# Token blocks of a two-block transformer kernel moved within SBUF: the first one to four of each stage at 0 to 48 bytes, the rest at 64

## The chip, the cores and the metric

One Trainium2 chip, one core. The metric is the device time of one execution in microseconds, from three runs of the kernel before, beside which one execution was taken with the hardware profiler.

## What is computed

The reference chains two transformer blocks over 256 tokens of width 2048, in fp32. The first one is a mixer (latent attention with a top-k choice of keys, block attention, two sigmoid gates), a cross attention to 256 memory rows, and a SwiGLU, with a layer norm behind each. The second one has a modulated norm, an mLSTM beside a Fourier mixing, and a gated feed-forward with a depthwise convolution. Nearly all of the work is products of the tokens with weights that are each used once:

```python
proj = x @ w_in                       # 2048 -> 9552 columns, split into q, c_kv, q_idx, ..., ga, gb
merged = g_a * (o_a @ w_o_dsa) + g_b * (o_b @ w_o_moba);  y = merged @ w_out
q = (x @ w_q);  k, v = jnp.split(mem @ w_kv, 2, axis=-1)
g, u = jnp.split(x @ w_in, 2, axis=-1);  y = (silu(g) * u) @ w_out      # 2048 -> 11264 -> 2048
```

## The kernel before, in words

**Operands.** Each fp32 value is split into a part hi, rounded to fp32r (the type in which PE makes one pass), and the rest lo; a product is hi·hi + hi·lo + lo·hi, three matmuls. The weights come as one stream of 438 tiles of 1 MB, 128 x 2048 each, over SP's queue into four buffers `raw`. ScalarE writes the hi part of each half tile into `whi` (line 478), VectorE the lo part into `wlo` (line 867); there are four half-tile buffers of each. PE waits for `lo_ready` once a half tile and counts `weights_used` when it is done with it, which frees the buffer for ScalarE.

**Tokens.** In six stages (`transpose_rows(n, ...)`, n = 0 to 5) the current activations are transposed on PE into PSUM (line 1422) and written as 16 blocks of 128 x 256 into `xhi` (ScalarE, lines 485 and 503) and `xlo` (VectorE, line 886), two blocks with each instruction. Stage 0 is the memory rows, 1 the tokens of the mixer, 2 those of the memory queries, 3 those of the first up projection (`up1`), 4 those of the mLSTM and Fourier products, 5 those of the second up projection (`up2`).

**Products.** `product` works off one half tile. In form T (line 1449) the stationary operand is a 128x128 piece of the weights and the moving one a block of 256 tokens: `for m` over four pieces and `for n` over the three pairs give 12 matmuls a block. In form N (line 1453) the stationary operand is half a block, the moving one 512 columns of weights (336 in one case). `chunk` goes over the 16 blocks once, 4 tiles and 192 matmuls of form T, for 512 output columns; PE's order is the order of the calls. The loops: `k_mem` one chunk (stage 0, form T), `v_mem` (N), `latent` (N), `q_idx` two chunks (T), `v_moba` two (N), `w_uk`/`w_uv`, `qk` six chunks (T), `gate_a` four chunks (T) with attention between their half tiles, `gates` twelve (T; four chunks of 16 blocks from x, eight short ones from `ohi`/`olo`), all stage 1; `q_mem` one chunk (stage 2); `up1` 22 chunks in a loop of 11 turns (stage 3); `lstm_gates`, `lstm_q`, `lstm_k` (T), `lstm_v` (N), `lstm_o` (T) and `fourier` (N) (stage 4), the last two with the heads' work between half tiles; `up2` 22 chunks (stage 5). Row-major products (`wide`, line 1488: output, down and memory projections) have the tokens stationary (`shi`/`slo`, `dhi`/`dlo`) and 512 columns of weights moving.

**Where things lie.** In this text the position of an operand is its byte offset in a partition, counted from the grid of 1024 bytes on which `whi` and `wlo` lie (at_shi lies on it too). Pieces of weights start at multiples of 512. SHIFT puts all blocks of `xhi` at 64, APART those of `xlo` at 64 + 256; `ohi`, `olo`, `ckhi` and `cklo` are at 64, and `shi`, `slo`, `dhi` and `dlo` at 0:

```python
        at_shi = place[0]
        place[0] += SHIFT
        at_xhi = place[0]
        xhi = sb("xhi", [P, KT, S], F32R)
        place[0] += APART
        at_xlo = place[0]
        xlo = sb("xlo", [P, KT, S], F32R)
```

Of the kernel before, what the change touches and what calls it, by code (L numbers as in the profile page):

```python
# [104 lines left out]
def two_blocks(nc, x, mem, stream, w_ada, cols, rows, ln_g, ln_b, norm_f, c_row, gate_bias, dft, out):  # L105
    with ExitStack() as ctx:
# [351 lines left out]
        def _(act):  # L458
# [22 lines left out]
            def x_upper(n):  # L481

                for b in range(8):
                    act.wait_ge(xT_done, 8 * n + b + 1)
                    act.activation(xhi[:, 2 * b:2 * b + 2].rearrange("p k t -> p (k t)"), ps[:, b], ACT.Copy)\
                       .then_inc(xhi_ready, 1)

            def x_upper_modulated(n, shift):

                act.wait_ge(mod_ready, n - 3)  # L490
                for b in range(8):
                    if b % 2 == 0:
# [10 lines left out]
                    act.activation(xhi[:, 2 * b:2 * b + 2].rearrange("p k t -> p (k t)"), modulated[:, b % 2], ACT.Copy)\  # L503
# [353 lines left out]
        def _(dve):  # L857
# [12 lines left out]
            def x_rest(n, src=None, shift=None):  # L870

                for b in range(8):
                    if src is not None and b % 2 == 0:
                        odd = b + 1
                        dve.wait_ge(xT_done, 8 * n + odd + 1)
                        if b >= 2:
                            dve.wait_ge(xlo_ready, 8 * n + b)
                        for f in range(2):
                            k = 2 * odd + f
                            ins = dve.tensor_scalar(modulated[:, 1, S * f:S * f + S], ps[:, odd, S * f:S * f + S],  # L880
                                                    scale_col[:, k:k + 1], mod[:, shift + k:shift + k + 1], ALU.mult, ALU.add)
# [527 lines left out]
        def _(pe):  # L1409
            def transpose_rows(n, src, ready=None, counts=None):  # L1410
# [3 lines left out]
                for t in range(T):  # L1414
                    for b in range(8):
# [41 lines left out]
            def chunk(g0, c, form, left=(xhi, xlo), tiles=4, k0=0, i=None, per=0, chunks=0, fresh=None, beside=None):  # L1457


                bank_pair(c, i, chunks)  # L1460
# [46 lines left out]

            pe.wait_ge(built, 6)
            transpose_rows(0, mem_nat, mem_landed, (16, 16))
            chunk(AT["k_mem"], CH["k_mem"], "T", fresh=0)  # L1510
            chunk(AT["v_mem"], CH["v_mem"], "N")
            pe.wait_ge(x_landed, 16)
            for c in (CH["k_mem"], CH["v_mem"]):
                pe.wait_ge(pair_read[c % 2], reads(c))
            transpose_rows(1, res)
            g, c = AT["latent"], CH["latent"]
            for n in range(6):
                product(g + n // 2, n % 2, c, "N", (xhi, xlo), 3 * n, min(3, KT - 3 * n), LATENT + IDX_DIM + IDX_HEADS, n == 0,
                        n == 5, fresh=1)
            g, c = AT["q_idx"], CH["q_idx"]  # L1520
            bank_pair(c)
            for s in range(4):
                for half in range(2):
                    product(g + s, half, c, "T", (xhi, xlo), 4 * s + 2 * half, 2, 512, s == 0 and half == 0, s == 3 and half == 1)
                if s == 2:

                    pe.wait_ge(ck_ready, 2)
# [8 lines left out]
            chunk(g + 4, c + 1, "T")  # L1536
            g, c = AT["v_moba"], CH["v_moba"]
            pe.wait_ge(cklo_ready, 1)
            pe.wait_ge(ki_ready, 1)
            for s in range(8):  # L1540
# [10 lines left out]
                        if t == T - 1:  # L1551
                            ins.then_inc(idx_done, 1)
                for half in range(2):
                    product(g + s, half, c + s // 4, "N", (xhi, xlo), 4 * (s % 4) + 2 * half, 2, 512, s % 4 == 0 and half == 0,
                            s % 4 == 3 and half == 1)
            for name, form in (("w_uk", "T"), ("w_uv", "N")):
                for half in range(2):
                    bank_pair(CH[name] + half)
                    product(AT[name], half, CH[name] + half, form, (ckhi, cklo), 0, 2, 512, True, True)
            with pe.Fori(0, 3) as i:  # L1560
                for q in range(2):
                    chunk(AT["qk"] + 4 * q, CH["qk"] + q, "T", i=i, per=8, chunks=1)


            pe.wait_ge(idx_relu, IDX_HEADS)
# [1 line left out]
            with pe.Fori(0, 2) as i:  # L1567
                for q in range(4):
# [1 line left out]
                    if q % 2 == 0:  # L1570
                        bank_pair(c, i, 1)
                    for n in range(4):
                        product(g0 + 2 * q + n // 2, n % 2, c, "T", (xhi, xlo), 8 * (q % 2) + 2 * n, 2, 512, q % 2 == 0 and n == 0,
                                q % 2 == 1 and n == 3, i, 8)
                        if n == 0:
                            pe.wait_ge(qv_ready, at(4 * q + 4, i, 16))
# [24 lines left out]
            with pe.Fori(0, 2) as i:  # L1601
                for unit in range(2):
                    g, c = g0 + 8 * unit, c0 + 3 * unit
                    chunk(g, c, "T", (ohi, olo), 2, 0, i, 16, 3)
                    chunk(g + 2, c + 1, "T", i=i, per=16, chunks=3)
                    chunk(g + 6, c + 2, "T", (ohi, olo), 2, 8, i, 16, 3)
# [3 lines left out]
            chunk(AT["q_mem"], CH["q_mem"], "T", fresh=2)  # L1610


            c = CH["q_mem"]
# [24 lines left out]
            transpose_rows(3, res, res_ready, (4, 5, 6))  # L1638
            with pe.Fori(0, FC) as i:
                for q in range(2):  # L1640
                    chunk(AT["up1"] + 4 * q, CH["up1"] + q, "T", i=i, per=8, chunks=1, fresh=3 if q == 0 else None)
            wide("down1", FC, (dhi, dlo[0]), (CH["up1"] + 2 * FC - 2, CH["up1"] + 2 * FC - 1))

            pe.wait_ge(sq_ready, 8)
            transpose_rows(4, xn, xn_ready, (1, 2, 2))
            g, c = AT["lstm_gates"], CH["lstm_gates"]
            for half in range(2):
                product(g, half, c, "T", (xhi, xlo), 8 * half, 8, P, half == 0, half == 1, fresh=4)
            chunk(AT["lstm_q"], CH["lstm_q"], "T")
            chunk(AT["lstm_k"], CH["lstm_k"], "T")  # L1650
            chunk(AT["lstm_v"], CH["lstm_v"], "N")
            chunk(AT["lstm_v"] + 4, CH["lstm_v"] + 1, "N")

            def gate_columns():

# [54 lines left out]

            for n in range(4):
                name, form = ("lstm_o", "T") if n < 2 else ("fourier", "N")
                chunk(AT[name] + 4 * (n % 2), CH[name] + n % 2, form, beside=heads_beside(n))


            def f_tokens(h):
# [44 lines left out]
            pe.wait_ge(sq_ready, 10)  # L1761
            transpose_rows(5, xn, xn_ready, (3, 4, 4))
            for q in range(2):
                chunk(AT["up2"] + 4 * q, CH["up2"] + q, "T", fresh=5 if q == 0 else None)
            gate_rows(1)
            with pe.Fori(0, FC - 1) as i:
                for q in range(2):
                    chunk(AT["up2"] + 8 + 4 * q, CH["up2"] + 2 + q, "T", i=i, per=8, chunks=1)
# [101 lines left out]
```

## Time and profile before

| | us |
|---|---|
| median of 3 runs | 2692.74 (2692.53 to 2694.37) |
| profiled execution, its own time | 2693.34 |
| its span, first to last instruction | 2691.7 |
| mean granted TensorE clock | 0.984 |

The page gives busy times by engine and the chain of work that ended last; the chain in order of time lists that chain's pieces, where consecutive matmuls of a line are one piece with their count; the timeline gives the start of each instruction. In the page's busy times a matmul's record, some 280 ns for 256 columns, overlaps the next one's, so the distance of starts tells the rate.

### The profile page before, as it was taken

To read this page: it belongs to the slowest core of one execution; us is meant where nothing else is said; L and a number is where in the kernel's file an instruction comes from. 1 tells how busy PE (TensorE), PEld (TensorE's weight loads), DVE (VectorE), ACT (ScalarE), POOL (GpSimd) and SP (SyncE) were. 2 spreads that over 40 slices of the span, in tenths; PEclk is the share of its full clock that TensorE was granted. 3 is DMA by queue.
4 is the path that set the end of the run, shared out by engine and by line. 5 is a ranking of instruction groups with operands and counts; after the bars stand their busy time and mean duration, and the time that the engine had idled before them with its cause. 6 is when DMAs were issued, how large, how long until landed. Compare 5 with 4: busy or idle time off the path is not lost.

```text
span 2691.7 us, 46200 instructions
## 1 busy us (share of the span) xinstructions
PE 2588.6 (96%) x18094; PEld 2416.8 (90%) x18094; DVE 1649.6 (61%) x1911; ACT 1253.4 (47%) x1513; POOL 87.1 (3%) x141
## 2 busy tenths in 40 slices
PE   7999999999889999999999979999899999999997
PEld 7979999999779999999988868978799999997885
DVE  3555466456758777767777764555656565655555
ACT  3454465444454444444444454434445555554443
POOL 0000000000101000000000010000000000000000
PEclk9999999999999999999999989999899999999998
DMA  7445534557646888888877725425355555555552
GB/s 272 175 154 195 184 138 156 188 216 280 253 157 266 313 335 314 336 311 336 338 291 293 277 110 188 156 95 187 125 175 186 186 187 187 187 187 187 187 197 99
DMA packets 79993, 579.04 MB, mean 215 GB/s; under 512 B 8880, under 2 KB 9008, under 8 KB 9776
## 3 DMA queue, kind: packets, MB, share of 16 engines
q1 hardware_dynamic: 64208, 465.60, 47.0%
q0 software_dynamic: 14000, 101.46, 9.8%
q10 hardware_dynamic: 1712, 10.95, 1.1%
q8 instruction: 53, 0.87, 0.1%
q14 instruction: 20, 0.16, 0.0%
HBM read 575.87 MB, written 2.10 MB: 215 GB/s over the span
## 4 chain that ended last, share of the span: by engine, by line
PE 95%; DVE 2%; issue 1%; POOL 1%; ACT 1%; DMA 0%; DVEq 0%; ACTq 0%; POOLq 0%; SPq 0%
PE ps L1449 59%; PE ps L1488 25%; PE ps L1453 7%; POOL small L401 1%; PE ps L1686 0%; DVE res L1118 0%; PE ps L1422 0%; DMA mem_nat<-in_mem 0%; DVE xlo L886 0%; DVE xn L1147 0%; PE ps L1549 0%; PE ps L1720 0%; PE ps L1752 0%; PE ps L1731 0%; PE ps L1582 0%
## 5 line engine op out<-in xcount | busy, mean ns | idle before, releaser
L867 DVE TENSOR_TENSOR wlo<-raw,whi 128x1024 fp32r<-128x1024 f32 x876 | 1059.0, 1224 | 824.1 <-ACT whi L478 819.4
L478 ACT ACTIVATE whi<-raw 128x1024 fp32r<-128x1024 f32 x876 | 917.3, 1060 | 1072.2 <-PE ps L1449 646.9
L1449 PE MATMUL ps<-xhi,whi 128*128 128x256 f32 x4240 | 1191.1, 281 | 17.1 <-DVE wlo L867 8.2
L1449 PE MATMUL ps<-xhi,wlo 128*128 128x256 f32 x4240 | 1188.4, 280 | 0.0
L1449 PE MATMUL ps<-xlo,whi 128*128 128x256 f32 x4240 | 1187.7, 280 | 0.0
L1449 PEld LDWEIGHTS ps<-xhi,whi 128*128 128x128 f32 x4240 | 798.8, 188 | 18.8 <-issue 11.6
L1449 PEld LDWEIGHTS ps<-xlo,whi 128*128 128x128 f32 x4240 | 800.1, 189 | 0.4
L1449 PEld LDWEIGHTS ps<-xhi,wlo 128*128 128x128 f32 x4240 | 798.7, 188 | 0.0
L1488 PE MATMUL ps<-whi,dhi 128*128 128x512 f32 x704 | 217.7, 391 | 4.1 <-DVE conv L1368 4.1
L893 DVE SCALAR_TENSOR_TENSOR ada<-ada,cb 128x2048 f32<-128x2048 f32 x96 | 219.3, 2285 | 0.0
L1488 PE MATMUL ps<-wlo,dhi 128*128 128x512 f32 x704 | 217.7, 390 | 0.0
L1488 PE MATMUL ps<-whi,dlo 128*128 128x512 f32 x704 | 217.3, 390 | 0.0
L1488 PEld LDWEIGHTS ps<-whi,dhi 128*128 128x128 f32 x704 | 132.4, 188 | 31.8 <-issue 4.5
L1488 PEld LDWEIGHTS ps<-wlo,dhi 128*128 128x128 f32 x704 | 132.7, 189 | 27.8
L1488 PEld LDWEIGHTS ps<-whi,dlo 128*128 128x128 f32 x704 | 132.7, 189 | 27.7
L1453 PE MATMUL ps<-whi,xhi 128*128 128x512 f32 (+1 forms) x256 | 100.3, 392 | 0.5 <-DVE xlo L886 0.5
L1453 PE MATMUL ps<-wlo,xhi 128*128 128x512 f32 (+1 forms) x256 | 98.6, 385 | 0.0
L1453 PE MATMUL ps<-whi,xlo 128*128 128x512 f32 (+1 forms) x256 | 98.6, 385 | 0.0
L1488 PE MATMUL ps<-whi,shi 128*128 128x512 f32 x288 | 89.4, 392 | 5.0 <-DVE slo L1050 3.1
L1488 PE MATMUL ps<-wlo,shi 128*128 128x512 f32 x288 | 89.5, 392 | 0.0
L1488 PE MATMUL ps<-whi,slo 128*128 128x512 f32 x288 | 89.2, 391 | 0.0
L1368 DVE SCALAR_TENSOR_TENSOR conv<-ps,col,conv 128x255 f32<-128x255 f32 x176 | 72.7, 476 | 18.9 <-ACT conv L817 18.8
(256 smaller groups left out, 1771.7 us busy)
## 6 DMA issues: line engine op xcount, KB each, us to landing
raw<-in_stream SPq DMA_DIRECT2D x438, 1024.0 KB, 4.8
ada<-in_w_ada POOLq DMA_DIRECT2D x96, 1024.0 KB, 6.7
gamma<-in_ln_g ACTq DMA_DIRECT2D x3, 1024.0 KB, 7.0
beta<-in_ln_b ACTq DMA_DIRECT2D x3, 1024.0 KB, 11.0
mem_nat<-in_mem SPq DMA_DIRECT2D x2, 1024.0 KB, 7.6
res<-in_x SPq DMA_DIRECT2D x1, 2048.0 KB, 21.4
res<-in_x ACTq DMA_DIRECT2D x1, 2048.0 KB, 9.8
out<-xn SPq DMA_DIRECT2D x4, 512.0 KB, 2.7
```

Of the source, the lines that this page charges most:

```text
L401: pool.tensor_tensor(rstd(n, 0, w), var(n, 0, w), expo[:, 0:w], ALU.pow).then_inc(rstd_ready, 1)
L478: act.activation(whi[:, h % 4], raw[g % 4][:, 1024 * half:1024 * half + 1024], ACT.Copy)\
L867: dve.tensor_tensor(wlo[:, h % 4], raw[g % 4][:, 1024 * half:1024 * half + 1024], whi[:, h % 4].bitcast(F32), ALU.subtract).then_inc(lo_re ...
L893: dve.scalar_tensor_tensor(out=ada[slot][:], in0=ada[slot][:], scalar=1.0, in1=cb[:], op0=ALU.mult, op1=ALU.mult, accum_out=mod[:, bass.ds ...
L1368: ins = dve.scalar_tensor_tensor(out=conv[:, q, S * m + to:S * m + to + S - 1], in0=bank[:, S * m + fro:S * m + fro + S - 1], scalar=col[: ...
L1449: ins = pe.matmul(o, w[:, k, P * m:P * m + P], a[:, kt], start=begins and n == 0 and m % 2 == 0, stop=ends and n == 2, skip_group_check=True)
L1453: ins = pe.matmul(o, a[:, kt, P * m:P * m + P], w[:, k, :], start=begins and n == 0, stop=ends and n == 2, skip_group_check=True)
L1488: ins = pe.matmul(ps[:, 4 * t + 2 * half + n], a[:, s, P * t:P * t + P], w[:, h % 4, 512 * n:512 * n + 512], start=first and a is hi and w ...
```

## The change

The tensors `xhi` and `xlo` start at at_shi and at at_shi + 16384 + 256, each 64 bytes longer, and each block gets a skew of its own: block kt of stage n lies at 1024·kt + SKEW[n][min(kt, last)] bytes. So in stages 0, 2 and 4 the blocks 0 to 3 lie at 0, 16, 32 and 48, in stage 1 block 0 at 48, in stage 3 block 0 at 0, in stage 5 blocks 0 and 1 at 0 and 48, and all other blocks at 64. What follows in SBUF stays where it was, except the scratch tensors that share these bytes (`gate_row`, `gamma` and `beta`, 64 bytes lower). The calls of `product` and `chunk` name the stage with `tokens(n)`, or `blocks_in(hi, lo)` for tensors without skew; line 503 is changed as line 485 is.

```diff
 SHIFT = 64
 APART = 256

+SKEW = [(0, 16, 32, 48, 64), (48, 64), (0, 16, 32, 48, 64), (0, 64), (0, 16, 32, 48, 64), (0, 48, 64)]
+
+def skew(n, kt):
+    return SKEW[n][min(kt, len(SKEW[n]) - 1)] // 4
+
+def block_of(x, n, kt):
+    first = S * kt + skew(n, kt)
+    return x[:, first:first + S]
+
+def blocks_of(x, n, b):
+    first, step = 2 * b * S + skew(n, 2 * b), S + skew(n, 2 * b + 1) - skew(n, 2 * b)
+    return x[:, first:first + 2 * step].rearrange("p (k t) -> p k t", k=2)[:, :, 0:S]
...
         at_shi = place[0]
-        place[0] += SHIFT
         at_xhi = place[0]
-        xhi = sb("xhi", [P, KT, S], F32R)
-        place[0] += APART
-        at_xlo = place[0]
-        xlo = sb("xlo", [P, KT, S], F32R)
+        xhi = sb("xhi", [P, KT * S + SHIFT // 4], F32R)
+        at_xlo = at_xhi + 4 * KT * S + APART
+        place[0] = at_xlo
+        xlo = sb("xlo", [P, KT * S + SHIFT // 4], F32R)
...
-                    act.activation(xhi[:, 2 * b:2 * b + 2].rearrange("p k t -> p (k t)"), ps[:, b], ACT.Copy)\
+                    act.activation(blocks_of(xhi, n, b), ps[:, b].rearrange("p (k t) -> p k t", k=2), ACT.Copy)\
                        .then_inc(xhi_ready, 1)
...
-                    hi = xhi[:, 2 * b:2 * b + 2].rearrange("p k t -> p (k t)")
-                    lo = xlo[:, 2 * b:2 * b + 2].rearrange("p k t -> p (k t)")
-                    dve.tensor_tensor(lo, ps[:, b] if src is None else src[:, b % 2], hi.bitcast(F32), ALU.subtract)\
+                    full = ps[:, b] if src is None else src[:, b % 2]
+                    dve.tensor_tensor(blocks_of(xlo, n, b), full.rearrange("p (k t) -> p k t", k=2),
+                                      blocks_of(xhi, n, b).bitcast(F32), ALU.subtract)\
                        .then_inc(xlo_ready, 1)
...
+            def tokens(n):
+                return (lambda kt: block_of(xhi, n, kt)), (lambda kt: block_of(xlo, n, kt))
+
+            def blocks_in(hi, lo):
+                return (lambda kt: hi[:, kt]), (lambda kt: lo[:, kt])
...
-                                ins = pe.matmul(o, w[:, k, P * m:P * m + P], a[:, kt], start=begins and n == 0 and m % 2 == 0,
+                                ins = pe.matmul(o, w[:, k, P * m:P * m + P], a(kt), start=begins and n == 0 and m % 2 == 0,
                                                 stop=ends and n == 2, skip_group_check=True)
...
-                                ins = pe.matmul(o, a[:, kt, P * m:P * m + P], w[:, k, :], start=begins and n == 0,
+                                ins = pe.matmul(o, a(kt)[:, P * m:P * m + P], w[:, k, :], start=begins and n == 0,
                                                 stop=ends and n == 2, skip_group_check=True)
```

## Rows read from the trace of the kernel before

**Rows 1.** The page: span, and busy time by engine.
```profile
span 2691.7 us, 46200 instructions
...
PE 2588.6 (96%) x18094; PEld 2416.8 (90%) x18094; DVE 1649.6 (61%) x1911; ACT 1253.4 (47%) x1513; POOL 87.1 (3%) x141
```

**Rows 2.** The page: chain that ended last, by line.
```profile
PE ps L1449 59%; PE ps L1488 25%; PE ps L1453 7%; POOL small L401 1%; PE ps L1686 0%; DVE res L1118 0%; PE ps L1422 0%; DMA mem_nat<-in_mem 0%; DVE xlo L886 0%; DVE xn L1147 0%; PE ps L1549 0%; PE ps L1720 0%; PE ps L1752 0%; PE ps L1731 0%; PE ps L1582 0%
```

**Rows 3.** Chain in order of time: start us, length us, what.
```profile
43.62 22.42 PE ps L1453 x96
...
201.71 135.69 PE ps L1449 x1152
...
457.78 181.17 PE ps L1449 x1536
...
742.30 22.02 PE ps L1449 x192
...
815.41 497.76 PE ps L1449 x4224
1313.16 239.40 PE ps L1488 x1056
...
1974.69 452.28 PE ps L1449 x3840
```

**Rows 4.** Timeline of PE, stage 2: start us, length us.
```profile
742.30 0.35 PE L1449 MATMUL ps<-xhi,whi 128*128 128x256 f32 x1 [1.40 <-issue]
742.49 0.28 PE L1449 MATMUL ps<-xlo,whi 128*128 128x256 f32 x1
...
764.02 0.28 PE L1449 MATMUL ps<-xhi,wlo 128*128 128x256 f32 x1
```

**Rows 5.** Timeline of PE, stage 3.
```profile
815.41 0.38 PE L1449 MATMUL ps<-xhi,whi 128*128 128x256 f32 x1 [0.35 <-DVE xlo L886]
815.63 0.28 PE L1449 MATMUL ps<-xlo,whi 128*128 128x256 f32 x1
...
1312.88 0.28 PE L1449 MATMUL ps<-xhi,wlo 128*128 128x256 f32 x1
```

**Rows 6.** Windows, stages 2 and 3: busy us (count), clock, DMA share, GB/s.
```profile
core 0: us, PE busy (x) PEld busy (x) DVE busy (x) ACT busy (x) POOL busy (x), PEclk, DMA share, GB/s
742.50:764.20 21.70, 21.70 (x192) 21.60 (x191) 11.62 (x12) 8.87 (x10) 0.00 (x0) 1.00 0.48 170
815.60:1312.90 497.30, 497.30 (x4224) 497.30 (x4224) 366.49 (x328) 226.31 (x218) 35.03 (x66) 1.00 0.84 321
```

**Rows 7.** Timeline of PE, attention loop, two re-entries.
```profile
353.24 0.36 PE L1449 MATMUL ps<-xhi,whi 128*128 128x256 f32 x1
353.44 0.28 PE L1449 MATMUL ps<-xlo,whi 128*128 128x256 f32 x1
...
353.91 0.28 PE L1449 MATMUL ps<-xhi,wlo 128*128 128x256 f32 x1
...
422.72 0.36 PE L1449 MATMUL ps<-xhi,whi 128*128 128x256 f32 x1
422.92 0.28 PE L1449 MATMUL ps<-xlo,whi 128*128 128x256 f32 x1
...
425.41 0.28 PE L1449 MATMUL ps<-xhi,wlo 128*128 128x256 f32 x1
```

**Rows 8.** Timeline of PE, stage 5 before the clock rises.
```profile
1928.06 0.41 PE L1449 MATMUL ps<-xlo,whi 128*128 128x256 f32 x1
1928.27 0.41 PE L1449 MATMUL ps<-xhi,wlo 128*128 128x256 f32 x1
```

**Rows 9.** Groups by form: copies into xhi, subtractions into xlo.
```profile
L485 ACT ACTIVATE xhi<-ps 128x512 fp32r<-128x512 f32 x32 | 16.1, 625 | 26.4 <-PE ps L1422 26.4
...
L886 DVE TENSOR_TENSOR xlo<-ps,xhi 128x512 fp32r<-128x512 f32 x32 | 19.5, 683 | 19.3 <-ACT xhi L485 19.3
```

**Rows 10.** Waits in stage 3: us in total, times, longest.
```profile
ACT whi L478 <- PE ps L1449: 218.1, 140, 1.8
```

More of the change, by code:

```diff
@@ L1452, in product, with chunk @@
                                 o = ps[:, 2 * (c % 2) + m, 0:width]
-                                ins = pe.matmul(o, a[:, kt, P * m:P * m + P], w[:, k, :], start=begins and n == 0,
+                                ins = pe.matmul(o, a(kt)[:, P * m:P * m + P], w[:, k, :], start=begins and n == 0,
                                                 stop=ends and n == 2, skip_group_check=True)
                 ins.then_inc(weights_used, 1)
-            def chunk(g0, c, form, left=(xhi, xlo), tiles=4, k0=0, i=None, per=0, chunks=0, fresh=None, beside=None):
+            def chunk(g0, c, form, left, tiles=4, k0=0, i=None, per=0, chunks=0, fresh=None, beside=None):
                 bank_pair(c, i, chunks)
@@ L1509, in _ @@
             transpose_rows(0, mem_nat, mem_landed, (16, 16))
-            chunk(AT["k_mem"], CH["k_mem"], "T", fresh=0)
-            chunk(AT["v_mem"], CH["v_mem"], "N")
+            chunk(AT["k_mem"], CH["k_mem"], "T", tokens(0), fresh=0)
+            chunk(AT["v_mem"], CH["v_mem"], "N", tokens(0))
             pe.wait_ge(x_landed, 16)
@@ L1517, in _ @@
             for n in range(6):
-                product(g + n // 2, n % 2, c, "N", (xhi, xlo), 3 * n, min(3, KT - 3 * n), LATENT + IDX_DIM + IDX_HEADS, n == 0,
+                product(g + n // 2, n % 2, c, "N", tokens(1), 3 * n, min(3, KT - 3 * n), LATENT + IDX_DIM + IDX_HEADS, n == 0,
                         n == 5, fresh=1)
@@ L1523, in _ @@
                 for half in range(2):
-                    product(g + s, half, c, "T", (xhi, xlo), 4 * s + 2 * half, 2, 512, s == 0 and half == 0, s == 3 and half == 1)
+                    product(g + s, half, c, "T", tokens(1), 4 * s + 2 * half, 2, 512, s == 0 and half == 0, s == 3 and half == 1)
                 if s == 2:
@@ L1535, in _ @@
                     ins.then_inc(small_T, 1)
-            chunk(g + 4, c + 1, "T")
+            chunk(g + 4, c + 1, "T", tokens(1))
             g, c = AT["v_moba"], CH["v_moba"]
@@ L1553, in _ @@
                 for half in range(2):
-                    product(g + s, half, c + s // 4, "N", (xhi, xlo), 4 * (s % 4) + 2 * half, 2, 512, s % 4 == 0 and half == 0,
+                    product(g + s, half, c + s // 4, "N", tokens(1), 4 * (s % 4) + 2 * half, 2, 512, s % 4 == 0 and half == 0,
                             s % 4 == 3 and half == 1)
@@ L1558, in _ @@
                     bank_pair(CH[name] + half)
-                    product(AT[name], half, CH[name] + half, form, (ckhi, cklo), 0, 2, 512, True, True)
+                    product(AT[name], half, CH[name] + half, form, blocks_in(ckhi, cklo), 0, 2, 512, True, True)
             with pe.Fori(0, 3) as i:
                 for q in range(2):
-                    chunk(AT["qk"] + 4 * q, CH["qk"] + q, "T", i=i, per=8, chunks=1)
+                    chunk(AT["qk"] + 4 * q, CH["qk"] + q, "T", tokens(1), i=i, per=8, chunks=1)
             pe.wait_ge(idx_relu, IDX_HEADS)
@@ L1572, in _ @@
                     for n in range(4):
-                        product(g0 + 2 * q + n // 2, n % 2, c, "T", (xhi, xlo), 8 * (q % 2) + 2 * n, 2, 512, q % 2 == 0 and n == 0,
+                        product(g0 + 2 * q + n // 2, n % 2, c, "T", tokens(1), 8 * (q % 2) + 2 * n, 2, 512, q % 2 == 0 and n == 0,
                                 q % 2 == 1 and n == 3, i, 8)
@@ L1603, in _ @@
                     g, c = g0 + 8 * unit, c0 + 3 * unit
-                    chunk(g, c, "T", (ohi, olo), 2, 0, i, 16, 3)
-                    chunk(g + 2, c + 1, "T", i=i, per=16, chunks=3)
-                    chunk(g + 6, c + 2, "T", (ohi, olo), 2, 8, i, 16, 3)
+                    chunk(g, c, "T", blocks_in(ohi, olo), 2, 0, i, 16, 3)
+                    chunk(g + 2, c + 1, "T", tokens(1), i=i, per=16, chunks=3)
+                    chunk(g + 6, c + 2, "T", blocks_in(ohi, olo), 2, 8, i, 16, 3)
             wide("out1", 4, reads_of=(c0 + 10, c0 + 11))
@@ L1609, in _ @@
             transpose_rows(2, res, res_ready, (1, 2, 3))
-            chunk(AT["q_mem"], CH["q_mem"], "T", fresh=2)
+            chunk(AT["q_mem"], CH["q_mem"], "T", tokens(2), fresh=2)
             c = CH["q_mem"]
@@ L1640, in _ @@
                 for q in range(2):
-                    chunk(AT["up1"] + 4 * q, CH["up1"] + q, "T", i=i, per=8, chunks=1, fresh=3 if q == 0 else None)
+                    chunk(AT["up1"] + 4 * q, CH["up1"] + q, "T", tokens(3), i=i, per=8, chunks=1, fresh=3 if q == 0 else None)
             wide("down1", FC, (dhi, dlo[0]), (CH["up1"] + 2 * FC - 2, CH["up1"] + 2 * FC - 1))
@@ L1647, in _ @@
             for half in range(2):
[L1648 to L1652, printed above, removed]
+                product(g, half, c, "T", tokens(4), 8 * half, 8, P, half == 0, half == 1, fresh=4)
+            chunk(AT["lstm_q"], CH["lstm_q"], "T", tokens(4))
+            chunk(AT["lstm_k"], CH["lstm_k"], "T", tokens(4))
+            chunk(AT["lstm_v"], CH["lstm_v"], "N", tokens(4))
+            chunk(AT["lstm_v"] + 4, CH["lstm_v"] + 1, "N", tokens(4))
             def gate_columns():
@@ L1712, in _ @@
                 name, form = ("lstm_o", "T") if n < 2 else ("fourier", "N")
-                chunk(AT[name] + 4 * (n % 2), CH[name] + n % 2, form, beside=heads_beside(n))
+                chunk(AT[name] + 4 * (n % 2), CH[name] + n % 2, form, tokens(4), beside=heads_beside(n))
             def f_tokens(h):
@@ L1763, in _ @@
             for q in range(2):
-                chunk(AT["up2"] + 4 * q, CH["up2"] + q, "T", fresh=5 if q == 0 else None)
+                chunk(AT["up2"] + 4 * q, CH["up2"] + q, "T", tokens(5), fresh=5 if q == 0 else None)
             gate_rows(1)
@@ L1767, in _ @@
                 for q in range(2):
-                    chunk(AT["up2"] + 8 + 4 * q, CH["up2"] + 2 + q, "T", i=i, per=8, chunks=1)
+                    chunk(AT["up2"] + 8 + 4 * q, CH["up2"] + 2 + q, "T", tokens(5), i=i, per=8, chunks=1)
             pe.wait_ge(gate_ready, 2)
```

2 lines of the change are left out of this document (1 added, 1 removed).

## The prediction

> **What bounds the kernel now.** I read the page first. PE is busy for 2588.6 of 2691.7 us [rows 1], and the chain that ended last lies on PE for nearly its whole length; 59% of the span is line 1449 alone, the matmul whose stationary operand is a 128x128 piece of streamed weights and whose moving operand is one block of 256 tokens, 25% is line 1488 and 7% line 1453 [rows 2]. The profiled execution took 2693.3 us with 2691.7 us of span, so 1.6 us lie around it, and it stands 0.6 us above the median of 2692.7 us. PE's busy time can't be used as a rate, as each record overlaps the next; I take starts instead. The chain in order of time merges matmuls of one line into pieces, and length over count is the step from one start to the next [rows 3]: 497.76 us for 4224 in the first up projection (117.8 ns), 135.69 us for 1152 (117.8), 452.28 us for 3840 (117.8), but 22.02 us for 192 at 742.30 (114.7).
>
> The timeline says what is odd about that one. In the projection of the memory queries (stage 2), from the second matmul at 742.49 to the 192nd at 764.02 there are 190 steps in 21.53 us, 113.3 ns each [rows 4]. In the up projection (stage 3), from 815.63 to 1312.88 there are 4222 steps in 497.25 us, 117.8 ns each [rows 5]. Line, shapes, operand addresses and granted clock (1.00, the 2.4 GHz level) are the same [rows 6]. The same two rates stand beside each other in the attention loop: 22 steps from 422.92 to 425.41 take 2.49 us (113.2 ns), those after 353.44 go at 117.5 to 118 [rows 7]. So at one and the same position PE has two gaits, which I call fast (113.3 ns, 272 cycles of 2.4 GHz) and slow (117.8 ns, 283 cycles). One that is entered lasts to the next break in the stream: 4222 steps without a change. The first step after a break is 0.19 and 0.20 us ahead of the two fast stretches, 0.22 and 0.20 ahead of two slow ones, so what decides is finer than these rows. At 1.2 GHz there is only one rate: 0.21 us a step [rows 8], one cycle a column.
>
> **What the change does.** Blocks of xhi and xlo from the fifth on (stages 0, 2, 4), the second (1, 3) or the third (5) stay at the very addresses they had: 64 bytes was put ahead of the tensor, now it is added to the block. The blocks ahead of them move to 0, 16, 32 or 48. Nothing is removed or added on any queue: the same matmuls, waits, semaphores and DMAs in the same order. Three things could cost.
>
> (a) The 48 copies and 48 subtractions that write blocks now write two pieces of 256 columns instead of 512 in one. Their rows are 625 and 683 ns [rows 9]. A second piece could cost nothing or, as an upper bound, double them; at 0.1 us each the eight of a stage, of which some two are ahead of its first matmul, would give 0.2 us a stage and 1 us in all. I take 0; a stage's first weights cover the rest.
>
> (b) The alignment of the two reads of PE. T-form products stream a block past weights. That the relative position matters has one clue in the trace: line 1488, both operands at 0, takes 239.40 us for 1056 matmuls of 512 columns, 226.7 ns (544 cycles, 17/16 per column, which is also the fast gait's 272/256); line 1453, the same sizes with its stationary block at 64, takes 22.42 us for 96, 233.5 ns (560 cycles) [rows 3]. So a position of 0 is the cheaper of the two there. The N-form products over moved blocks are some 130 matmuls; at 6.8 ns each they could gain 0.9 us. I take 0.
>
> (c) The gait. The moved blocks are the first that each chunk streams, and also the ones running when a stage starts or when the clock rises from 1.2 GHz [rows 8]. Each shift of 16, 48 or 64 bytes between two blocks shifts the moving read against the weight load that runs beside it, which is what could carry PE from one gait into the other; the blocks at 64 then go on in it. Matmuls of T form in chunks that pass moved blocks without other work between their halves: stage 0 has 167 at full clock; stage 1 has 384, 1152 and 1536; stage 3 4224; stage 4 406; stage 5 4200. That is 12,069, and at 4.45 ns (117.78 less 113.33) 53.7 us. The 192 of stage 2 are fast already. The attention loop and the mLSTM output gate, 768 and 384 matmuls, are broken every 24 to 48 and start anew at 64, so I leave them (bound: 5.1 us more).
>
> Passing the moved blocks costs: 12 chunks with one in stage 1, 22 in stage 3, 22 with two in stage 5 and about 13 in stages 0 and 4 make 91 blocks of 12 matmuls, 1092. No row shows a block at 16, 32 or 48. Between the fast gait (0) and 122 ns (8.9 ns above it; the mirror of the fast gait about the slow one, 9.7 us) I take the slow gait, 4.9 us. Sum: 53.7 - 4.9 = 48.8 us off 2693.3, or 2644.5, and 2644 against the median.
>
> Feeding a faster PE is no problem. In stage 3, where the DMA queues are fullest (0.84 of their time, 321 GB/s [rows 6]), ScalarE waits 218.1 us in 140 waits for PE to free a weight buffer [rows 10]; 4% more demand turns some of that into work. The stage's 19 us come out of these waits, not out of PE's.
>
> A rule that speaks against the change: the Trainium skill (TensorE: Matmul & The Clock Gate, Step-by-step: what each phase is for) says that PE reads moving operand and weights through two independent ports, so that loading weights takes nothing from a running matmul. By it positions of the two are nothing to each other, and the sum would be 0. The trace disagrees in part: two rates at full clock [rows 4, 5] are more than one port's speed explains.
>
> **The rivals.**
> Partly: the gait is drawn in each stage by itself, and two or one of the three long stages are caught. Stages 3 and 5 alone give 37.5 less 3.5 us, 2659; stage 3 or 5 alone some 2676. For it: different breaks ahead of each stage [rows 4, 5, 7]; the same loop entering one gait at 422.92 and the other at 353.44. Against: once caught, the pattern repeats alike in each of 22 chunks, so it is hardly lost midway.
>
> Nothing: the moved blocks pass and the blocks at 64 fall back to the slow gait, which held through 22 chunks without one change. 2693, perhaps plus 1 for (a).
> The Trainium skill (SBUF — State Buffer, Door 1: The DMA port swizzle) gives lines of 16 bytes and a price for crossing into a new one. All old and new positions are whole lines, so by that too nothing would change; no row tests it.
>
> Slower: a third gait. The blocks at 48 or 0 push the weight load into a worse phase than the slow gait and the blocks at 64 keep it. Its price by mirror is 4.45 ns a matmul above 117.8: stage 3 or 5 alone +18.8, 2711.5; if it stays within the 1092 matmuls of the moved blocks, +4.9, 2697.6. It decides from the point at which the mean step over a chunk is above 117.8 ns. For it: the N form, at 64, is dearer than line 1488 at 0, so positions can cost, and stage 2 has a fast gait to lose (0.8 us). Against: in 12,000 steps none such lasts.
>
> Faster still: PE reaches one column a cycle at 2.4 GHz, 106.7 ns, as it does at 1.2 GHz [rows 8]. In stages 3 and 5 alone 11.1 ns x 8424 = 94 us, 2600. No row at full clock shows it.
>
> **How the numbers follow.** Fast in all long stages 0.42, partly 0.24, nothing 0.13, slower 0.15, faster still 0.06. The likeliest is 2644; its own range is 2636 (the broken loops too, moved blocks free) to 2652. The range for 8 in 10 holds this case with the broken loops and (b) added, the partial one, the unchanged one and the small form of the slower one (2697.6), and leaves out the third gait held through a stage and the full-speed case: 2632 to 2698. Faster by over 0.2% (5.4 us, about what a measurement can tell from no change): 0.42 + 0.24 + 0.06 = 0.72; same 0.13; slower 0.15.
>
> **What would show it.** In the profile of the changed kernel: the chain's pieces of line 1449 in stages 3 and 5 with length over count of 113.5 to 114 ns instead of 117.8, both at once if I am right, one if it is partly; pieces of lines 1488 unchanged at 226.7 ns; the attention loop still a mixture. In the timeline of a chunk the first 12 (or 24, 48) matmuls of each 192 may have a step of their own, and the change of gait should fall there or just behind. ScalarE's waits for PE in stage 3 shrink by about 19 us. I am wrong if the steps at 64 bytes still are 117.8 ns, if they change gait inside a chunk away from the moved blocks, or if the time moves while the step of line 1449 does not.

## The result, and the profile after

The changed kernel takes 2680.7 us in the median of six runs (2679.7 to 2686.3) against 2693.5 for the kernel before (2692.5 to 2694.4); the ratio is 0.9954, with an interval from 0.9942 to 0.9965. That is 12.8 us where 49 were forecast. First the page of the changed kernel: span, busy time by engine, the lines of the chain. The line numbers are moved: 1475 was 1449 (form T), 1479 was 1453 (form N), 1514 was 1488 (row-major products), 503 was 485, 496 was 478, 903 was 886.

```profile
span 2679.4 us, 46200 instructions
...
PE 2576.5 (96%) x18094; PEld 2405.0 (90%) x18094; DVE 1649.4 (62%) x1911; ACT 1253.8 (47%) x1513; POOL 87.1 (3%) x141
...
PE ps L1475 59%; PE ps L1514 25%; PE ps L1479 7%; POOL small L419 1%; PE ps L1440 1%; PE ps L1712 0%; DVE res L1136 0%; DVE xlo L903 0%; DVE xn L1165 0%; PE ps L1575 0%; PE ps L1746 0%; PE ps L1778 0%; PE ps L1757 0%; PE ps L1608 0%; PE ps L1620 0%
```

The span is 12.3 us shorter and the split over lines is what it was in [rows 1, 2]. The chain in order of time (start us, length us, what), which answers to [rows 3]:

```profile
42.59 22.38 PE ps L1479 x96
...
200.04 130.94 PE ps L1475 x1152
...
451.19 175.01 PE ps L1475 x1536
...
729.57 22.25 PE ps L1475 x192
...
804.60 498.48 PE ps L1475 x4224
1303.08 239.41 PE ps L1514 x1056
...
1962.46 452.81 PE ps L1475 x3840
```

Length over count gives the step from one matmul to the next. The six qk chunks of stage 1 go at 113.7 ns (130.94 us for 1152, before 135.69), the twelve of the gates loop at 113.9 (175.01 for 1536, before 181.17). Stage 3 stays at 118.0 ns (498.48 for 4224, before 497.76), stage 5 at 117.9 (452.81 for 3840, before 452.28). Line 1514 is unchanged at 226.7 ns, and line 1479 takes 233.1 where line 1453 took 233.5. So there are two gaits as read, and of the three long stages the change brought stage 1 alone from one to the other. The terms: qk -4.75 us, gates loop -6.16, the other T-form pieces of stages 0 and 1 -1.4, stage 2 +0.2, stage 3 +0.7, stage 5 +0.5, each from one profiled execution against one. The stretch from the end of the first down projection to the end of `lstm_v`, just ahead of the mLSTM output gate, is 121.8 us instead of 124.0, which is -2.1. Together that is -12.9, against -12.3 for the span; the remaining 0.6 us lie in the pieces and waits between them.

Where the gait changes is to be seen in the timeline of PE, here the second qk chunk of the changed kernel (start us, length us):

```profile
221.70 0.28 PE L1475 MATMUL ps<-xhi,whi 128*128 128x256 f32 x1
...
223.12 0.28 PE L1475 MATMUL ps<-xhi,whi 128*128 128x256 f32 x1
...
243.52 0.28 PE L1475 MATMUL ps<-xhi,whi 128*128 128x256 f32 x1
```

The chunk's first matmul starts at 221.70. Block 0, at 48 bytes, has the 12 steps up to 223.12, 1.42 us or 118.3 ns each. From 223.12, the first matmul on block 1 at 64 bytes, to 243.52, the first of the next chunk, there are 180 steps in 20.40 us: 113.3 ns. All six qk chunks repeat this. In stages 3 and 5 the chunks repeat too, but with the steps at 64 bytes at 117.8 ns.

The copies and subtractions in two pieces, and the wait of ScalarE for PE in stage 3, against [rows 9] and [rows 10]; then the window of stage 3 (length, busy us by engine, clock, DMA share, GB/s), against [rows 6]:

```profile
L503 ACT ACTIVATE xhi<-ps 128x512 fp32r<-128x512 f32 x32 | 16.1, 625 | 26.5 <-PE ps L1440 26.5
```
```profile
L903 DVE TENSOR_TENSOR xlo<-ps,xhi 128x512 fp32r<-128x512 f32 x32 | 19.5, 683 | 19.3 <-ACT xhi L503 19.3
```
```profile
ACT whi L496 <- PE ps L1475: 218.9, 140, 1.8
```
```profile
804.70:1303.00 498.30, 498.30 (x4225) 498.30 (x4226) 366.60 (x328) 226.29 (x218) 35.03 (x66) 1.00 0.83 321
```

625 and 683 ns are what they were, so writing two pieces of 256 columns costs nothing here. Clock, DMA share and waits in stage 3 have hardly moved, as its gait has not changed.

### The profile page after: what moved, and what is told of

It is laid out like the page before. It is cut to its first block, busy times and chain, and to the rows that moved or that the text cites. A ratio compares the mean times of both kernels' runs of the same rounds, so it can differ in the third digit from the quotient of the medians.

```text
span 2679.4 us, 46200 instructions
## 1 busy us (share of the span) xinstructions
PE 2576.5 (96%) x18094; PEld 2405.0 (90%) x18094; DVE 1649.4 (62%) x1911; ACT 1253.8 (47%) x1513; POOL 87.1 (3%) x141
## 4 chain that ended last, share of the span: by engine, by line
PE 95%; DVE 2%; issue 1%; ACT 1%; POOL 1%; DMA 0%; DVEq 0%; ACTq 0%; POOLq 0%
PE ps L1475 59%; PE ps L1514 25%; PE ps L1479 7%; POOL small L419 1%; PE ps L1440 1%; PE ps L1712 0%; DVE res L1136 0%; DVE xlo L903 0%; DVE xn L1165 0%; PE ps L1575 0%; PE ps L1746 0%; PE ps L1778 0%; PE ps L1757 0%; PE ps L1608 0%; PE ps L1620 0%
## 5 line engine op out<-in xcount | busy, mean ns | idle before, releaser
L1475 PEld LDWEIGHTS ps<-xhi,whi 128*128 128x128 f32 x4240 | 800.0, 189 | 19.4 <-issue 10.9
```

Source lines behind the costliest of these rows:

```text
L1475: ins = pe.matmul(o, w[:, k, P * m:P * m + P], a(kt), start=begins and n == 0 and m % 2 == 0, stop=ends and n == 2, skip_group_check=True)
```

## Experiments

All kernels are the changed one with another table of skews. To save room L stands in the diffs below for `(0, 16, 32, 48, 64)`, the four blocks. A stage is "caught" when its steps at 64 bytes are fast, "missed" when they are slow. Times are the median and range of the executions; a ratio is against executions of the kernel before that ran beside them, with its 95% interval. Steps are length over count of the chain's pieces. Stages are judged from the one profiled execution of a run.

**e1: stage 1's entry in stages 3 and 5 as well.**

```diff
-SKEW = [L, (48, 64), L, (0, 64), L, (0, 48, 64)]
+SKEW = [L, (48, 64), L, (48, 64), L, (48, 64)]
```

> Stages 3 and 5 get stage 1's entry: one block at 48, the rest at 64. Theory A (the step from a block at 48, entered from 64, to 64 catches the fast gait in any stage): in each of the 44 chunks 12 matmuls at about 118.5 ns and then 180 at 113.3, so up1's 4224 matmuls take some 480 us instead of 498.5 and up2's last 3840 some 436.5 instead of 452.8; the kernel goes from 2680.7 to about 2646 us. Theory B (stage 1 is caught for a reason of its own, the matmuls ahead of it or its loop): stages 3 and 5 stay at 117.8 ns, the time at 2680 to 2681 us.

Measured: 2654.9 us (2644.1 to 2666.4), ratio 0.9869 [0.9828, 0.9911]. The profiled execution took 2644.5 us; of its chain:

```profile
804.66 481.00 PE ps L1475 x4224
...
1942.35 436.41 PE ps L1475 x3840
```

Steps of 113.9 and 113.7 ns in stages 3 and 5: both stages can be caught, with a block at 48 instead of 0, or of 0 and 48. That is theory A, and the profiled execution takes almost the 2646 us that it gave. But the four executions are 2644.5, 2665.4, 2666.4 and 2644.1: two groups, which no theory had.

**e2: only stage 1 has its moved block.**

```diff
+SKEW = [(64,), (48, 64), (64,), (64,), (64,), (64,)]
```

> Only stage 1 has its moved block; all others have every block at 64, as in the kernel before. If the stages are independent: stage 1 as in the changed kernel (the six qk chunks 130.9 us, the gates loop 175.0), stage 2 fast again throughout (22.0), stages 3 and 5 at 117.8 ns with 497.8 and 452.3 us. That is 11 to 12 us off 2693.5, so 2682. If the stages hang together (the gait is handed on), stage 3 or 5 changes its gait and the time moves by 18 us or more.

Measured: 2683.6 us (2681.5 to 2688.8), ratio 0.9961 [0.9947, 0.9975]. The profile is of the longest execution, 2688.8 us:

```profile
199.88 130.94 PE ps L1475 x1152
...
451.30 181.23 PE ps L1475 x1536
...
736.14 22.93 PE ps L1475 x192
```

Stages 3 and 5 are as before. But in this execution the gates loop was missed (118.0 ns), although its blocks lie as in the changed kernel, and stage 2 took 22.93 us, 117.8 ns a step after its first dozen, although its blocks lie at the addresses at which it took 22.02 in [rows 3]. So the gait in which a stage begins isn't fixed by the program. Stage 2's first step behind the break was 0.27 us here and 0.19 in [rows 4].

**e8: the reverse, stage 1 undone.**

```diff
+SKEW = [L, (64,), L, (0, 64), L, (0, 48, 64)]
```

> The changed kernel with stage 1 put back to 64 for all blocks. If stage 1 carries the gain: qk 135.7 and gates 181.2 us again, 10.9 us more than the changed kernel, 2691 to 2692 us; the rest of the change, its blocks at 0, 16, 32, 48 in stages 0, 2 and 4 and at 0 and 48 in 3 and 5, is then worth some 1 to 2 us. If the gain lay elsewhere, 2681 us.

Measured: 2692.1 us (2687.1 to 2694.4, ten executions), ratio 0.9994 [0.9985, 1.0004].

```profile
201.95 135.69 PE ps L1475 x1152
...
458.10 181.17 PE ps L1475 x1536
...
818.22 498.47 PE ps L1475 x4224
...
1974.12 452.81 PE ps L1475 x3840
```

qk 117.8, gates 117.9, stage 3 118.0 and stage 5 117.9 ns. Stage 1 carries the gain, and the interval leaves the rest of the change between 4 us gained and 1 us lost.

**e3: one position for a whole stage.**

```diff
+SKEW = [L, (48,), L, (0,), L, (32,)]
```

> No change of position within a stage: all blocks of stage 1 at 48, of stage 3 at 0, of stage 5 at 32. Theory A1 (the position alone sets the rate, the entry is only a matter of which blocks have which): stage 1 would run at the rate that its block at 48 has, about 118.5 ns, stage 3 at that of its block at 0, 118 to 119. Theory A2 (a change of position does it, the position by itself has both gaits): any of the three can be at 113.3 or 117.8 ns throughout. Time 2675 to 2700 us.

Measured in one execution: 2701.1 us.

```profile
201.80 136.34 PE ps L1475 x1152
...
816.30 507.13 PE ps L1475 x4224
...
1983.10 452.28 PE ps L1475 x3840
```

Steady at 48 the step is 118.3 ns (qk), at 0 it is 120.1 (stage 3), at 32 117.8 (stage 5). The position has a price of its own, 0 being the dearest, and none of these three stages runs at 113.3. The gates loop of this kernel holds the plainest evidence for what makes the fast gait. There chunks on x, all at 48, alternate with chunks on `ohi`/`olo`, at 64. Groups by form of that loop (count, busy us, mean ns of one):

```profile
L1475 PE MATMUL ps<-xhi,whi 128*128 128x256 f32 x256 | 72.0, 281 | 0.0
...
L1475 PE MATMUL ps<-ohi,whi 128*128 128x256 f32 x256 | 70.9, 277 | 1.6 <-DVE olo L1059 1.6
```

A record is 277 ns long on average on `ohi` and 281 on `xhi`; the fast gait of stage 2 had records of 276 and the slow one of 279. In the timeline each of the stretches of 192 matmuls at 64 that follow a chunk at 48 has 192 fast steps, from the first matmul on. So here the fast gait at 64 is entered by the step from 48 to 64, and between tensors as well as between blocks of one.

**e4: other distances.**

```diff
+SKEW = [L, (16, 64), L, (16, 64), L, (32, 64)]
```

> The moved block of stages 1 and 3 at 16, that of stage 5 at 32. If only a step of 16 bytes into 64 catches the fast gait, all three are slow: qk 135.7, up1 498, up2's last 3840 452.5 us, and the kernel takes some 2691 us. If any distance but 64 does it, all three are fast and it takes some 2647 us. Mixed results rank the distances.

Measured in one execution: 2676.6 us.

```profile
202.03 135.74 PE ps L1475 x1152
...
818.26 497.91 PE ps L1475 x4224
...
1974.58 436.27 PE ps L1475 x3840
```

From 16 nothing was caught (117.8 and 117.9 ns); from 32 stage 5 was (113.6). Both theories fall: it isn't only a step of 16 bytes into 64 that catches, and not every distance but 64 does. That 16 catches nothing rests on this one execution.

**e7: one block at 32 in all three long stages.**

```diff
+SKEW = [L, (32, 64), L, (32, 64), L, (32, 64)]
```

> One block at 32 in stages 1, 3 and 5. It caught the fast gait in stage 5 with 180 of 192. Theory A (32 to 64 catches as well as 48 to 64): up1 480 to 481, up2's last 3840 436 us, qk 131, so 2644 us where all are caught. Theory B (32 catches from some entries only): one or two of the three stay at 117.8, 2662 or 2680 us, perhaps in groups.

Measured: 2656.8 us (2650.7 to 2657.6), ratio 0.9857 [0.9841, 0.9873].

```profile
201.73 132.51 PE ps L1475 x1152
...
454.15 181.12 PE ps L1475 x1536
...
814.00 481.68 PE ps L1475 x4224
...
1954.91 436.27 PE ps L1475 x3840
```

Stages 3 and 5 at 114.0 and 113.6 ns, qk in part (115.0; the first two chunks of the six were slow, the others fast), the gates loop missed (117.9). Theory B: 32 catches from some entries only. In up1 too the first two chunks were slow in part or whole, and the fast gait came with the third.

**e5: the four blocks in all stages.**

```diff
+SKEW = [L, L, L, L, L, L]
```

> All stages get the four blocks at 0, 16, 32, 48. In every profile so far the stages that have them (2 and 4) went through 48 matmuls of mixed steps and then 143 or 144 fast ones, whatever came before, while one block at 48 held in the gates loop twice and failed once. Theory A (the ladder catches the fast gait whatever the gait it is entered in; one block does so only from some): up1 some 22 x 22.2 = 488 us and up2's last 3840 some 444 us, in every execution, so times close together, near 2663 us. Theory B (it is drawn for each stage at its start, ladder or not): times in two or more groups some 10 to 20 us apart.

Measured: 2655.8 us (2651.1 to 2658.3), ratio 0.9859 [0.9843, 0.9875], in one group.

```profile
453.67 175.33 PE ps L1475 x1536
...
805.69 484.40 PE ps L1475 x4224
...
1947.99 440.13 PE ps L1475 x3840
```

All caught: 114.6 (qk, 132.03 us), 114.1, 114.7 and 114.6 ns. The time is 7 us below what theory A gave, which had 22.2 us a chunk where 22.0 were measured. The price of four blocks against one is 440.13 less 436.41, 3.7 us over 20 chunks.

**e12: the last two rungs alone.**

```diff
+SKEW = [L, (32, 48, 64), L, (32, 48, 64), L, (32, 48, 64)]
```

> The last two rungs alone, blocks at 32 and 48, in stages 1, 3 and 5. Theory A (the ladder works by its last rungs): 168 fast of 192 in each chunk, up1 482 to 483, up2's last 3840 438 to 439, qk 131.5, gates 175.2 in every execution, 2650 us with a spread below 8 us. Theory B (all four rungs are needed, as each takes in some gaits): groups again, up to 2666.

Measured: 2688.9 us (2686.3 to 2691.8, ten executions), ratio 0.9990 [0.9979, 1.0001].

```profile
200.89 135.66 PE ps L1475 x1152
...
456.69 179.55 PE ps L1475 x1536
...
812.87 497.61 PE ps L1475 x4224
...
1967.95 452.15 PE ps L1475 x3840
```

117.8 ns in qk and both up projections, and both theories fall, since the time lies above B's too. 48 caught, and 32 caught, yet 32 and then 48 did not, while 0, 16, 32, 48 does. The gates loop, 1.6 us shorter than when slow, shows more. Its timeline has the first matmul at 64 behind its first moved blocks, and the first one of its next moved blocks:

```profile
470.92 0.28 PE L1475 MATMUL ps<-xhi,whi 128*128 128x256 f32 x1
...
511.72 0.28 PE L1475 MATMUL ps<-xhi,whi 128*128 128x256 f32 x1
```

That is 360 steps in 40.80 us, 113.3 ns: entered slow, 32 and 48 caught the fast gait. Behind the next pair, entered fast, the steps are 117.8 ns and stay so. So where the last moved block lies doesn't decide alone: it counts as well how PE comes to the moved blocks.

**e10: the skew in xhi alone.**

```diff
-                return (lambda kt: block_of(xhi, n, kt)), (lambda kt: block_of(xlo, n, kt))
+                return (lambda kt: block_of(xhi, n, kt)), (lambda kt: block_of(xlo, n, kt, True))
```

The added argument, given where xlo is written too, makes `skew` return 64 bytes; the table is that of e1.

> One block at 48 in stages 1, 3 and 5, but for xhi alone; all blocks of xlo stay at 64 + 256. Of the three matmuls of a triple, two stream xhi and one xlo. Theory A (what counts is that the streamed blocks shift together): the 12 matmuls of block 0 alternate between positions and the gait behind them is as drawn, slow in at least one long stage, 2662 us or more. Theory B (the shift of xhi suffices, as the last matmul ahead of the first block at 64 streams xhi): all caught, 2644 to 2649 us.

Measured in one execution: 2692.4 us.

```profile
201.39 135.70 PE ps L1477 x1152
...
814.92 497.75 PE ps L1477 x4224
...
1973.63 452.29 PE ps L1477 x3840
```

117.8 ns in all. In this execution the shift of xhi alone caught nothing, where that of both tensors caught qk and up2 in every profile. In the gates loop of this kernel the steps on `ohi`/`olo` were fast from the second of the first 96 matmuls on, by the way in which the loop began, and with the first block of xhi at 48 they became slow for good: a moved block can lose the gait as well.

**e6, e9, e13: e1's kernel again, for the two groups.** No edit.

> The kernel with one block at 48 in stages 1, 3 and 5 once more, since its four executions fell in two groups, 2644 and 2666 us. Theory A (a long stage is missed in some executions): times at 2644, at 2662 to 2666 (one long stage slow, 17 to 18 us, or two lesser ones) and perhaps 2680; should the profile be of the upper group, one of up1 and up2 is at 117.8 ns throughout and the other at 113.6. Theory B (the upper group is a disturbance of the chip and no matter of the gait): an upper profile shows both at 113.6 ns and longer waits elsewhere.

> The kernel with one block at 48 in stages 1, 3 and 5 a third time; its eight executions lay at 2644 to 2651 (five) and 2662 to 2666 (three and one), and both profiles were of the lower group. Theory A (in the upper group a long stage is missed): an upper profile shows up1 near 498 or up2 near 452, or the gates loop at 181. Theory B (a disturbance): all are caught in an upper profile too. A lower profile decides nothing.

> The kernel with one block at 48 in stages 1, 3 and 5 a fourth time, for a profile of its upper group. If the profile is of that group (2662 us or more): theory A (a stage is missed), one of the two up projections at 117.8 ns a step or several lesser stages slow; theory B (no matter of the gait), all at 113.6 to 113.9. A profile at 2644 to 2651 us decides nothing.

Measured: 2656.6 us (2648.8, 2664.2, 2651.5, 2661.8), ratio 0.9873 [0.9851, 0.9896]; 2664.7 (2649.2, 2664.6, 2664.7, 2669.9, 2667.3), ratio 0.9912 [0.9893, 0.9930]; and 2661.3 in one execution. (The eight executions ahead of e9 lay four in each group.) The profiles of e6 and e9 are of 2648.8 and 2649.2 us and decide nothing: up1 481.0 and up2's last 3840 436.4 us in both. That of e13 is of the upper group:

```profile
804.38 498.04 PE ps L1475 x4224
...
1959.14 436.42 PE ps L1475 x3840
```

Stage 3 ran at 117.9 ns through all 22 chunks, stage 5 at 113.7. The same program had 481.0 us in three other profiles. So theory A holds: in the upper group up1 is missed, 17 us; the two other profiles of that group, of e14 and e15 below, say the same.

The timeline of up1's first chunk shows what lies behind. In e1, e6 and e9 it starts fast, PE has a longer step behind its 49th matmul (174 to 178 ns), and behind it the steps at 64 are slow to the chunk's end; then the block at 48 of the second chunk catches, and the other 21 chunks are fast. In e13 the chunk starts slow, and 21 more blocks at 48 change nothing. In e14 (below) it starts fast, the longer step is 154 ns, and none of the next 21 blocks at 48 catches either. Here is that step in e1 and then in e14:

```profile
810.27 0.34 PE L1475 MATMUL ps<-xhi,whi 128*128 128x256 f32 x1
810.45 0.28 PE L1475 MATMUL ps<-xlo,whi 128*128 128x256 f32 x1
```
```profile
811.79 0.32 PE L1475 MATMUL ps<-xhi,whi 128*128 128x256 f32 x1
811.95 0.28 PE L1475 MATMUL ps<-xlo,whi 128*128 128x256 f32 x1
```

So the slow gait of 117.8 ns has more than one form: out of one a block at 48 leads into the fast gait, another is back behind each such block, chunk after chunk. In these five profiles it is settled in the first chunk which of them up1 has, and the rate doesn't tell them apart.

**e11, e17: what seemed to catch each stage at the least cost.**

```diff
+SKEW = [L, L, L, (32, 64), L, (32, 64)]
```

> Each stage with what caught it in all its profiles at the least cost: the four blocks in stages 0, 1, 2 and 4, one block at 32 in 3 and 5. Theory A (the four blocks catch the gates loop, one at 32 the up projections, each by itself): qk 132.0, gates 175.3, up1 481.7, up2's last 3840 436.3 us, so 2650 to 2651 us. Theory B (it is drawn anew by what is ahead of a stage): one of them slow, 2656 or 2668 us, in groups.

> The fastest version so far (one block at 32 in stages 3 and 5, the four blocks elsewhere) once more. Its four executions lay at 2647.7 to 2650.7 us; with 48 instead of 32 in stage 5 up1 was missed in its profile. Theory A (a catch of up1 by one block is drawn in each execution): some executions at 2662 to 2667 us. Theory B (32 in both is safe): one group again.

Measured: 2649.2 us (2647.7 to 2650.7), ratio 0.9850 [0.9833, 0.9866], and 2649.7 us (2646.9 to 2650.2), ratio 0.9836 [0.9820, 0.9852]. In both profiles up1 takes 481.7 to 481.8, up2's last 3840 436.3, qk 132.0 us. Nine of nine executions are below 2651 us. In both profiles up1's fast gait begins with the third of the 22 chunks. In e17's profile stage 2 was missed (23.33 us for its 192, against 22.25) with the four blocks in place, so not even these catch each time; 0.6 of the 1.1 us are the gait, most of the rest three of its first steps at 0.21 us, the rate of 1.2 GHz.

**e14, e15: which up projection is missed.**

```diff
+SKEW = [L, L, L, (48, 64), L, (32, 64)]    # e14
+SKEW = [L, L, L, (32, 64), L, (48, 64)]    # e15
```

> The fastest version so far (the four blocks in stages 0, 1, 2, 4; one at 32 in 3 and 5) with the one block of stage 3 at 48 instead of 32. If it is up1 that one block at 48 misses in some executions: two groups, near 2648 and near 2665 us. If it is up2 or stage 1: one group, 2647 to 2650 us.

> The same with the block of stage 5 at 48 and that of stage 3 at 32. If it is up2 that is missed: two groups, near 2649 and near 2665 us. If it is up1 or stage 1: one group, 2648 to 2651 us. Should both of these kernels keep to one group, the upper one came from stage 1 with up1 or up2, or from something that this split does not touch.

Measured: e14 2666.7 us (2664.0 to 2669.1, all four in the upper group), ratio 0.9900 [0.9885, 0.9915]; e15 2660.9 us (2645.4, 2650.1, 2660.9, 2661.6, 2664.1), ratio 0.9857 [0.9832, 0.9882]. e14's profile has up1 at 497.9 and up2's last 3840 at 436.3. That of e15, taken at 2661.6 us, was to show up2 missed if the block at 48 in stage 5 made the upper group:

```profile
803.85 497.48 PE ps L1475 x4224
```

It was up1 again, 117.8 ns, this time with its block at 32; up2 was caught (436.4). Counting profiles, one block at 48 caught up1 in three of five, one at 32 in three of four, and up2 in eleven of eleven. e11 and e15 differ only in stage 5, which lies behind up1, yet all nine executions of e11's table stayed below 2651 us and three of five of e15's took the upper time. One difference is on record that neither table makes: e13, e14 and e15 ran on one chip, where eight of ten executions were in the upper group, and e11, e17 and e7 on three others, where one block at 32 in up1 never gave the upper time. With one block at 48 in up1 the upper group came on all four chips that had it, so the chip isn't all of it. As e15's table ran on the one chip alone and e11's never on it, the runs don't separate chip and table.

**e16: the four blocks in up1, one block in up2.**

```diff
+SKEW = [L, L, L, L, L, (48, 64)]
```

> The four blocks in stages 0 to 4, one at 48 in stage 5 alone (caught in 5 of 5 profiles). Theory A (up1 is the stage where one block is missed in some executions, the four blocks catch it in all): up1 484.4 us, up2's last 3840 436.4, one group within some 6 us near 2652. Theory B (the four blocks are missed too now and then): an execution at 2663 us or more.

Measured: 2648.3 us (2647.8 to 2655.8), ratio 0.9835 [0.9819, 0.9850].

```profile
455.16 175.76 PE ps L1475 x1536
...
809.26 484.40 PE ps L1475 x4224
...
1953.66 436.41 PE ps L1475 x3840
```

Stage 3 at 114.7, stage 5 at 113.6, the gates loop at 114.4 ns. No execution reached 2663 us, and the profile is that of the longest one, so up1 was caught there too. Theory A, as far as these five executions and e5's four tell. e16 and e11's table are 44 to 45 us faster than the kernel before and some 32 us faster than the changed one, and can't be told from each other.

## Why the prediction was wrong

**Two gaits, 113.3 and 117.8 ns, at the same addresses and clock.** Right. e1's stage 3 is the same code as e13's, 481.0 against 498.0 us.

**The gait is changed by a step of position between blocks.** Right, and shown inside a chunk by the timeline of the changed kernel, between tensors by e3. That it works by shifting the read against the weight load was argued and no run moves the weights.

**(a), (b): no cost, no gain.** Right for the copies (625 and 683 ns), and for the N form within 0.1 us a piece. But for (b) I read a rule into [rows 3] that isn't there: position 0 is cheap on line 1488, where weights move and tokens stand. In form T with tokens moving, e3 has it as the dearest, 120.1 ns.

**(c) The catch in all long stages, 53.7 us.** This is the step that failed. I took the moved blocks, wherever they lie, to do the same thing, and stages 3 and 5 with them: 37.5 of the 53.7 us. Stage 1, block at 48, gave 10.9 us in qk and gates where 12.0 less 0.5 for the moved blocks were reckoned for these 2688 matmuls; the gates loop's first 96, ahead of its first moved block, stayed slow. Stages 3 (0) and 5 (0, 48) gave nothing and cost 0.7 and 0.5 us. e1 shows that the stages could be caught: with the block at 48, up1's length falls by 17 and up2's by 16 us, which is nearly what the sum had for them less the price of the moved block (16.8 from 497.8 to 481.0, forecast 17.6). The size per matmul was right; the condition was missing: one block at 48 or 32 directly ahead of 64 catches in most profiles, 0, 16, or 0 and 48 in none, and 32 and 48 only once, in the gates loop. For stages 3 and 5 of the change itself, 0 and 0, 48, that is two profiles (the changed kernel, e8) and sixteen executions, none of which lies 17 us below the others of its kernel.

**The price of the moved blocks, taken as the slow gait.** Near: 118.3 ns against 117.8 for a block at 48; for the four of e5 3.7 us more than one over 20 chunks, so about 62 ns a moved block of 12, that is some 5 ns a matmul over the fast gait where 4.45 were taken. The block at 0 was dearer, 120.2 ns in up1.

**The rival "partly", 0.24.** This is what happened, but in a form that it didn't have: it was worked out for stages 3 or 5, where stage 1's own share, 12 us, was never priced as a case. The range, 2632 to 2698, held the result only by its width; the forecast gain was nearly four times the one that came. (Its inner range has a slip: 2644 less 5.1 and 4.9 is 2634, not 2636.)

**The rival "nothing" by two ports.** e3 has 117.8, 118.3 and 120.1 ns at three positions of the tokens, with the weights where they were, so the position costs time. The Trainium skill (TensorE: Matmul & The Clock Gate, Step-by-step: what each phase is for) has the two reads independent. The trace doesn't bear out what the prediction drew from it, that positions are nothing to the time; whether the two reads meet is not shown. The Trainium skill (SBUF — State Buffer, Door 1: The DMA port swizzle) gives lines of 16 bytes. All positions here are whole lines, and their prices still differ.

**The rivals "slower", by a third gait, and "faster still".** Neither rate was seen to last at 64. A stage kept at 0 is slower by 9.4 us in up1 (507.13 against 497.76), which is a price of position.

**Once caught it lasts.** Right as long as nothing breaks the stream: 180 of 192 steps in each of up1's last 21 chunks in e1. But in its first chunk one step of 174 ns ended the fast gait, in e12's gates loop a pair of moved blocks did, and whether a stage is caught was taken as a property of the program, while e2, e13 and e17 show it drawn in each execution. The kernel before, too, had executions from 2685.6 to 2696.6 us beside the experiments.

What stays open is the cause in the memory itself: why one slow gait leads to the fast one over a block at 48 and another doesn't, and why four blocks catch where the last two of them mostly don't. The runs give the table, not the mechanism; that reads of weights and tokens collide in a pattern that repeats itself is an argument and wasn't measured.

## What to carry to other kernels

Take PE's rate from the distance of starts, stage by stage, and compare stages that run the same code; a stage a few per cent faster than its twin for no reason in the program can be worth much: here up to 45 us. Where PE streams for hundreds of microseconds without a break, try the placement of the first block that it streams in each chunk, and try it in each stage by itself. Here both halves of the split operand were moved together; moved alone, hi caught nothing in the one execution that tried it. Judge such an edit by profiles of several executions, and on more than one chip, as the gait is drawn anew in each: a median of three can be that of the lucky ones.

## What was not expected of the hardware

The step of a 128x256 fp32r matmul behind a 128x128 weight load, at 2.4 GHz, depends on where in SBUF the block of tokens lies, with the weights on their grid: 120.1 ns at 0, 118.3 at 48, 117.8 at 32, 117.8 or 113.3 at 64. Nothing in the addresses tells the last two apart; the way into the stretch does, and the slow gait has forms of the same rate that the next moved block treats differently. At 113.3 ns PE takes 272 cycles for 256 columns and on line 1514 544 for 512, the same 17/16 a column. And one and the same program differs by 17 us from execution to execution, according to whether the moved block catches one stage of 22 chunks.
